# Norm and router interleaved with the last output tiles, and a shorter routing, in a two-layer trunk with experts

### Which function is being tuned?

```python
xf = xt.astype(jnp.float32)                       # the normed rows, 1024 x 1024
p_group = softmax(xf @ w_group + b_group)         # 4 groups
g_w, g_idx = lax.top_k(p_group, 1)
sub_logits = einsum('td,gde->tge', xf, w_sub) + b_sub   # 4 x 8 experts
chosen = take_along_axis(sub_logits, g_idx[:, :, None], axis=1)[:, 0]
s_w, s_idx = lax.top_k(softmax(chosen), 2)
gate = g_w * (s_w / sum(s_w))
expert = g_idx * 8 + s_idx
# each expert runs blocks of 128 of its rows, exact, no row dropped
hid = silu(xblk @ w1[e]) * (xblk @ w3[e])         # 1024 -> 512
y   = hid @ w2[e]                                 # 512 -> 1024, times gate, summed per row
```

### What was edited?

In the last head and the last slice pair, the output product of tile t is followed on TensorE by the logits of tile t-2 and the transposes of tile t-1; VectorE and ScalarE follow tile by tile. The logits come out with rows on partitions, in 40 columns with the group columns padded to eight. For this the last head and the last slice pair are written out behind their loops, the last head turns output rows through one PSUM bank in place of two, the norm's ring of rows moves into two of the four weight buffers, and the router's weights are loaded by SP. Ranks come from one accumulating group of matmuls; overflow tables are made only if there is such a block; row lists of the first blocks are released ahead of gates, counts and scatter lists. The meetings around routing go.

```diff
+def leave_step(pe, m, s, layer, t, groups):
+    if t == 0:
+        pe.wait_ge(s.pj_act, groups + 2)
+    if t >= 2:
+        leave_logits(pe, m, s, layer, t - 2)
+    if t >= 1:
+        leave_turn(pe, m, s, layer, t - 1)
+    if t == TILES - 1:
+        leave_logits(pe, m, s, layer, t - 1)
+        leave_turn(pe, m, s, layer, t)
+        leave_logits(pe, m, s, layer, t)
+def leave_turn(pe, m, s, layer, t):
+    n = 1 + 2 * layer
+    pe.wait_ge(s.h, n * TILES + t + 1)
+    pe.wait_ge(s.n_lo, n * TILES + t + 2)
+    rows = m.hr[:, t % H_RING, :].rearrange("p (n c) -> p c n", c=DC)
+    for c in range(DC):
+        last = pe.transpose(m.turned[:, c * P:(c + 1) * P], rows[:, c, :], m.ident[:])
+    last.then_inc(s.n_tr, 1)
+def leave_logits(pe, m, s, layer, t):
...
+    pe.wait_ge(s.n_lo, (1 + 2 * layer) * TILES + t + 3)
...
+    for c in range(DC):
+        last = three(pe, m.ps[1][:, at:at + RP], m.ht_hi[:, c, cols], m.ht_lo[:, c, cols],
+                     r.hi[:, c, :], r.lo[:, c, :], c == 0, c == DC - 1)
 def heads_pe(pe, m, s):          # output tiles of a head
         for t in range(TILES):
-            if t + 1 < TILES:
+            if t + 1 < TILES and not last_head:
                 turn(t + 1)
             pe.wait_ge(s.ot_lo, h * TILES + t + 3)
             out_tile(pe, m, s, h * TILES + t, t, lambda c, part: ot[part][:, t, c * P:(c + 1) * P])
+            if last_head:
+                if t + 1 < TILES:
+                    turn(t + 1)
+                leave_step(pe, m, s, 0, t, GROUPS_AT_V)
 def heads_act(act, m, s):
+            if last and 1 <= t <= TILES:
+                leave_std(act, m, s, 0, HEADS, t - 1)
             if last and t >= 2:
-                next_std(act, m, s, 1, HEADS, t - 2, m.dec[:].rearrange("p t k -> p (t k)"))
+                leave_hi(act, m, s, 0, t - 2)
 def heads_dve(dve, m, s, step):
+            if last and 4 <= t:
+                leave_lo(dve, m, s, 0, t - 4)
+            if last and 3 <= t <= TILES + 2:
+                leave_scale(dve, m, s, 0, t - 3, step)
 def slice_(i, b, last):          # layer 1, VectorE
+        if last:
+            router_split(dve, m, s, 1, step)
+        for t in range(TILES + 2 if last else TILES):
+            if last and t >= 2:
+                leave_lo(dve, m, s, 1, t - 2)
+            if last and 1 <= t <= TILES:
+                leave_scale(dve, m, s, 1, t - 1, step)
+            if t < TILES:
+                add_rows(dve, m, s, i * (2 * TILES) + (HEADS + b) * TILES + t, t)
 def sp_program(sp, m, s, d):
+    sp.wait_ge(s.kd, HEADS)
+    route_load(sp, m, s, d, 0)
     sp_experts(sp, m, s, d, 0)
...
+    sp.wait_ge(s.mix_full, SLICES * 4)
+    route_load(sp, m, s, d, 1)
     sp_experts(sp, m, s, d, 1)
 def route_pe(pe, m, s, layer):
+    last = pe.matmul(base[:, 0:T_AT], m.before[:], flat, start=True, stop=False)
+    for t in range(TILES - 1):
+        after = TILES - 1 - t
+        last = pe.matmul(base[:, (t + 1) * EXPERTS:T_AT].rearrange("p (u e) -> p u e", e=EXPERTS), m.ones[:],
+                         m.emask[:, t:t + 1, :].to_broadcast([P, after, EXPERTS]), start=False, stop=(t == TILES - 2))
...
 def route_dve(dve, m, s, layer, step):
-    for t in range(TILES):
-        step(dve.tensor_tensor(m.pre[:, t + 1, :], m.pre[:, t, :], m.ps[0][:, t * EXPERTS:(t + 1) * EXPERTS], ALU.add))
...
+    dve.tensor_tensor(m.tok_idx[:, 0:EXPERTS], m.tok[:], base[:, T_AT + EXPERTS:T_AT + 2 * EXPERTS], ALU.add).then_inc(s.routed, 1)
...
+    dve.tensor_copy(m.ov_tab[:, OV:OV + 1], m.ovf[:, OV:OV + 1]).then_inc(s.routed, 1)
...
+def overflow_route_dve(dve, m, s, layer):     # only in the branch blocks > 0
...
 def pe_program, act_program, dve_program, pool_program:
-    meet(s, pe, 3, 2)
-    meet(s, pe, 3, 3)
-    meet(s, pe, 3, 4)
-    meet(s, pe, 3, 5)
-    meet(s, pe, 3, 6)
```

More of the change, by code:

```diff
@@ L234, in memory, with router @@
     m.ws = put("ws", [P, SG, P])
[L237 to L244, removed]
+    def router(at_end):
+        r = Names()
+        r.raw = put("r_raw", [P, DC, RP])
+        r.hi = put("r_hi", [P, DC, RP], F32R)
+        r.lo = put("r_lo", [P, DC, RP], F32R)
+        r.bias = put("r_bias", [P, RP])
+        assert at[0] <= at_end
+        return r
+    m.hr = m.raw[:, 2:4, :].rearrange("p a (b n) -> p (a b) n", n=D)
+    at[0] = after_ht
+    m.router = [router(after_ht + 4 * TILES * DK)]
+    at[0] = region
+    m.xg = put("xg", [P, 2, D])
+    m.xt_hi = put("xt_hi", [P, 2, DC, P], F32R)
+    m.xt_lo = put("xt_lo", [P, 2, DC, P], F32R)
+    m.sil = put("sil", [P, FF])
+    m.hid = put("hid", [P, FF])
+    m.hidt_hi = put("hidt_hi", [P, FF], F32R)
+    m.hidt_lo = put("hidt_lo", [P, FF], F32R)
+    m.y = put("y", [P, 2, D])
+    m.tok_col = put("tok_col", [P, 2, 8], U32)
+    m.dst_col = put("dst_col", [P, 2, 8], U32)
+    m.w_hi += [put(f"w_hi{k}", [P, PIECE], F32R) for k in range(SPLIT, MOE_SPLIT)]
+    m.w_lo += [put(f"w_lo{k}", [P, PIECE], F32R) for k in range(SPLIT, MOE_SPLIT)]
+    m.rowoh = put("rowoh", [P, TOP * TILES, P], BF16)
+    m.cv = put("cv", [P, TOP * TILES, 2, CV], BF16)
+    m.pick = put("pick", [P, TOP * TILES, EXPERTS])
+    m.eoh = put("eoh", [P, TOP * TILES, EXPERTS], BF16)
+    m.router.append(router(after_v_s))
+    m.logit = put("logit", [P, TILES, RP])
     m.gmax = put("gmax", [P, TILES, 8])
@@ L367, in semaphores @@
         "router_in", "router_hi", "router_lo", "route_product", "route_exp")]
-    s.r_tr, s.r_copied = sem("logits_turned"), sem("logits_copied")
+    s.planes = sem("row_base_planes")
+    s.ov_tabs = [sem(f"overflow_tables{k}") for k in range(2)]
     s.masked = sem("route_one_hot")
@@ L595, in tile_scale, with leave_std, leave_hi, leave_scale @@
     dve.scalar_tensor_tensor(out, m.x[:, t, :], m.rstd[:, t:t + 1], m.gain[:], ALU.mult, ALU.mult).then_inc(done, 1)
[L598 to L606, removed]
+def leave_std(act, m, s, layer, products, t):
+    act.wait_ge(s.y_used, (products - 1) * TILES + t + 1 + 2)
+    tile_std(act, m, s, 1 + 2 * layer, t, m.junk[layer][:])
+def leave_hi(act, m, s, layer, t):
+    act.wait_ge(s.n_tr, (1 + 2 * layer) * TILES + t + 3)
+    act.activation(m.ht_hi[:, :, t * P:(t + 1) * P], m.turned[:].rearrange("p (c n) -> p c n", c=DC),
+                   ACT.Copy).then_inc(s.n_hi, 1)
+def leave_scale(dve, m, s, layer, t, step):
+    n = 1 + 2 * layer
+    dve.wait_ge(s.h_free, layer * TILES + t + 1)
+    if t >= H_RING:
+        dve.wait_ge(s.n_tr, n * TILES + t - H_RING + 3)
+    tile_scale(dve, m, s, n, t, m.hr[:, t % H_RING, :], s.h, step)
+def leave_lo(dve, m, s, layer, t):
+    dve.wait_ge(s.n_hi, (1 + 2 * layer) * TILES + t + 1)
+    cols = slice(t * P, (t + 1) * P)
+    dve.tensor_tensor(m.ht_lo[:, :, cols], m.turned[:].rearrange("p (c n) -> p c n", c=DC),
+                      m.ht_hi[:, :, cols].bitcast(F32), ALU.subtract).then_inc(s.n_lo, 1)
+def leave_turn(pe, m, s, layer, t):
+    n = 1 + 2 * layer
+    pe.wait_ge(s.h, n * TILES + t + 1)
[5 more added lines that the diff above has]
+def leave_logits(pe, m, s, layer, t):
+    r = m.router[layer]
+    if t == 0:
+        pe.wait_ge(s.r_lo, layer + 1)
+    pe.wait_ge(s.n_lo, (1 + 2 * layer) * TILES + t + 3)
+    at = t * RP
+    cols = slice(t * P, (t + 1) * P)
+    for c in range(DC):
+        last = three(pe, m.ps[1][:, at:at + RP], m.ht_hi[:, c, cols], m.ht_lo[:, c, cols],
+                     r.hi[:, c, :], r.lo[:, c, :], c == 0, c == DC - 1)
+    if t == TILES - 1:
+        last.then_inc(s.r_mm, 1)
+def norm_dve(dve, m, s, n, step, between=None):
+    for t in range(TILES + 2):
+        if t < TILES:
             if t >= H_RING:
@@ L783, in heads_pe, with head @@
 def heads_pe(pe, m, s):
-    with pe.Fori(0, HEADS) as h:
+    def head(h, last_head):
         w = [m.w_hi, m.w_lo]
@@ L896, in heads_act, with heads_dve, head @@
     head(HEADS - 1, True)
-def heads_dve(dve, m, s):
-    def head(h):
+def heads_dve(dve, m, s, step):
+    def head(h, last):
         dve.wait_ge(s.head_in, h * 32 + 32)
@@ L926, in head @@
         dve.wait_ge(s.head_step, h * 2 + 2)
-        for t in range(TILES + 2):
+        if last:
+            router_split(dve, m, s, 0, step)
+        for t in range(TILES + 4 if last else TILES + 2):
             if t == 1:
@@ L1006, in sgu_pe, with pair @@
     gt = [m.gt_hi, m.gt_lo]
-    with pe.Fori(0, SLICES // 2) as i:
+    def pair(i, final):
         for b in range(2):
@@ L1031, in sgu_pe @@
                          lambda c, part: gt[part][:, c, t * P:(t + 1) * P])
+                if final and b == 1:
+                    if t == 2:
+                        pe.wait_ge(s.mix_used, SLICES * 4 + 2)
+                    leave_step(pe, m, s, 1, t, GROUPS_AT_U + SLICES * 4)
+    with pe.Fori(0, SLICES // 2 - 1) as i:
+        pair(i, False)
+    pair(SLICES // 2 - 1, True)
 def sgu_act(act, m, s):
@@ L1056, in slice_ @@
         if last:
-            for t in range(TILES):
-                next_std(act, m, s, 3, HEADS + SLICES, t, m.v_s[:, 0:D // SLICE, :].rearrange("p t n -> p (t n)"))
```

(137 more changed lines are left out.)

293 lines of the change are left out of this document (119 added, 174 removed).

### What does the profiler show before the change?

One profiled execution on the slowest core, in us unless ns is written; L12 is line 12 of the kernel. 1 busy time (PEld: TensorE's weight loads), 2 busy tenths in 40 slices (PEclk: granted clock), 3 DMA queues, 4 the chain that ended last, 5 costly groups with the idle time before them and its releaser, 6 DMA issues.

```text
span 2542.5 us, 33022 instructions
## 1 busy us (share of the span) xinstructions
PE 2300.3 (90%) x11868; PEld 1903.6 (75%) x11868; DVE 1644.6 (65%) x1557; ACT 1274.2 (50%) x1252; POOL 517.6 (20%) x420
## 2 busy tenths in 40 slices
PE   5899999966999999997899899999849999999991
PEld 3678788844887788885899788888628787888880
DVE  5242423367888888886632465565568888888885
ACT  5332222334777778775422212111327777778772
POOL 1000000001332334331100222222012232333321
PEclk8899999977999999998899999999869999999995
DMA  4302101035999999998432222122229999999985
GB/s 146 102 18 76 43 33 55 22 102 186 367 368 363 366 376 375 373 376 296 148 133 80 90 71 70 54 91 65 83 82 351 375 373 369 367 373 376 369 325 205
DMA packets 136335, 539.81 MB, mean 212 GB/s; under 512 B 29824, under 2 KB 62592, under 8 KB 85600
## 3 DMA queue, kind: packets, MB, share of 16 engines
q1 hardware_dynamic: 91392, 448.82, 47.8%
q0 software_dynamic: 33920, 90.06, 10.0%
q10 hardware_dynamic: 10976, 0.33, 0.2%
HBM read 516.07 MB, written 56.62 MB: 225 GB/s over the span
## 4 chain that ended last, share of the span: by engine, by line
PE 64%; DMA 13%; DVE 11%; ACT 6%; issue 5%; ACTq 1%; POOLq 0%; POOL 0%; DVEq 0%; SPq 0%
PE ps_pj L437 14%; PE ps_pj L439 13%; PE ps_pj L438 13%; DMA raw<-in_moe_w_dram 10%; PE ps_tr L437 6%; PE ps_tr L439 6%; PE ps_tr L438 6%; ACT w_hi L405 3%; DVE w_lo L411 3%; PE ps_tr L1344 1%; PE ps_aux L1023 1%; PE ps_tr L823 1%; DVE ht_lo L616 1%; PE ps_aux L816 1%; DVE x_sb L1649 1%
## 5 line engine op out<-in xcount | busy, mean ns | idle before, releaser
L411 DVE TENSOR_TENSOR w_lo<-raw,w_hi 128x2048 fp32r<-128x2048 f32 x424 | 972.5, 2297 | 291.4 <-ACT w_hi L405 288.8
L405 ACT ACTIVATE w_hi<-raw 128x2048 fp32r<-128x2048 f32 x424 | 813.1, 1918 | 397.3 <-DMA raw<-in_moe_w_dram 159.6
L437 PE MATMUL ps_pj<-w_hi,xt_hi 128*128 128x512 f32 x1024 | 412.2, 403 | 5.1 <-DVE xt_lo L1391 4.7
L439 PE MATMUL ps_pj<-w_hi,xt_lo 128*128 128x512 f32 x1024 | 406.2, 397 | 0.0
L438 PE MATMUL ps_pj<-w_lo,xt_hi 128*128 128x512 f32 x1024 | 405.3, 396 | 0.0
L437 PE MATMUL ps_pj<-w_hi,ht_hi 128*128 128x256 f32 x1024 | 294.5, 288 | 2.8 <-ACT v_out L1040 2.8
L439 PE MATMUL ps_pj<-w_hi,ht_lo 128*128 128x256 f32 x1024 | 289.0, 282 | 0.0
L438 PE MATMUL ps_pj<-w_lo,ht_hi 128*128 128x256 f32 x1024 | 288.9, 282 | 0.0
L437 PEld LDWEIGHTS ps_pj<-w_hi,xt_hi 128*128 128x128 f32 x1024 | 194.1, 190 | 49.9 <-DVE xt_lo L1391 5.5
L439 PEld LDWEIGHTS ps_pj<-w_hi,xt_lo 128*128 128x128 f32 x1024 | 193.2, 189 | 46.8
L438 PEld LDWEIGHTS ps_pj<-w_lo,xt_hi 128*128 128x128 f32 x1024 | 193.7, 189 | 43.7
(11 more groups left out here) (277 smaller groups left out, 3320.1 us busy)
## 6 DMA issues: line engine op xcount, KB each, us to landing
raw<-in_moe_w_dram SPq DMA_DIRECT2D x384, 1024.0 KB
raw<-in_sgu_w_in_dram SPq DMA_DIRECT2D x16, 1024.0 KB
raw<-in_gla_w_in_dram SPq DMA_DIRECT2D x8, 1024.0 KB
h_rows<-h POOLq DMA_DIRECT2D x16, 512.0 KB, 3.1
half<-y_rows POOLq DMA_DIRECT2D x16, 512.0 KB, 4.7
v_rows<-v_out POOLq DMA_DIRECT2D x8, 1024.0 KB, 5.1
raw<-in_sgu_w_out_dram SPq DMA_DIRECT2D x8, 1024.0 KB
v_s<-v_rows POOLq DMA_DIRECT2D x8, 1024.0 KB, 5.9
```

Source lines behind the costliest of these rows:

```text
L405: act.activation(m.w_hi[b % ring][:], m.raw[:, b % RAW, :], ACT.Copy).then_inc(st.hi, 1)
L411: dve.tensor_tensor(m.w_lo[b % ring][:], m.raw[:, b % RAW, :], m.w_hi[b % ring][:].bitcast(F32), ALU.subtract).then_inc(st.split, 1)
L437: pe.matmul(out, hi_l, hi_r, start=first, stop=False)
L439: return pe.matmul(out, lo_l, hi_r, start=False, stop=last)
```

### How fast was the old version?

| | |
|---|---|
| median of three runs | 2548.27 us (2547.48 to 2550.72) |
| profiled execution, its own time | 2544.14 us |
| span of the profile | 2542.5 us |
| mean granted clock of TensorE | 0.952 |
| TensorE / VectorE / ScalarE busy | 90% / 65% / 50% |
| chain that ended last | PE 64%, DMA 13%, DVE 11%, ACT 6%, issue 5% |

### What did the forecast say?

Experts were taken as bound by their weights, so time won before them reaches the end nearly whole. Net -3 and -6 us for the two layers, with 2 more from fewer meetings, made about -11: 2537 us, range 2515 to 2558.

### What happened to the run time?

Run time went up by 0.68%.

The changed kernel takes 2564.16 us (median of six runs, 2560.02 to 2572.08); the kernel before, in as many runs beside it, 2547.73 us (2545.89 to 2550.72). The ratio is 1.0068 with a 95% interval of 1.0054 to 1.0081: slower by 0.7%, some 16 us. The profiled execution took 2563.9 us, its span is 2562.2 us, and the mean granted clock of TensorE 0.939 where it was 0.952.

The account below looks back on a forecast made before the run.

Parts of the forecast that it names:

- The routing: Logits to first expert transpose, each layer: 35 us become about 20, 15 us less per layer.
- The step in layer 0: First layer's interleaved loop: a serial step of nearly 9 us, some 73 us to the last logit against 61, 12 lost.
- A slower outcome: First interleave: gaps drop the clock to 0.5, a step becomes about 14 us, time 2575 us; slower had chance 0.20.
- Layer 1: Second layer's interleave: ScalarE and VectorE alternate at about 7 us a step, VectorE awaits router weights; 8 to 9 us lost.
- the meetings of the engines: Fewer meetings between engines were to give 2 us more.

### Why was the prediction wrong?

The prediction was 2537 us, 11 us faster. The kernel became about 16 us slower, because the interleaving cost 55 us and the rest of the change gave back only 40. Of the 55 us the largest share that the runs set apart is TensorE's low granted clock in layer 0, 24 us of its stretch; a late start in layer 1 is 8; what is left no run sets apart. With the interleaving alone undone, and the new routing kept, the kernel took 2508.57 us: 40 us below the kernel before (ratio 0.9828, 0.9801 to 0.9855).

**The routing** was right. From logits to the first expert transposes 35 us were to become 20, 15 less per layer; it became 18.8 and 19.5 us, 16.7 and 15.8 less. It reached the end: with the interleaving undone the span fell by 35.5 us, and the two routings were 32.7 us shorter.

**The step in layer 0** failed. The loop's step on TensorE (the output product of one tile, the turning of the next output rows, the wait for the low half of the norm, the logits and the transposes of earlier tiles) was said to take nearly 9 us, and the stretch from the first output product to the logits 73 us. The parts were nearly right (24 logit matmuls at 0.11 us are 2.6 us, not the 2.4 counted), but each was priced at full clock. In the trace a full step takes 13.7 us and the stretch 105.5 us where it had been 62.3, at a granted clock of 0.65. That the clock is a cause, and not the chain between the engines alone, was shown by giving TensorE more to do: with 18 idle-filling matmuls per step the stretch fell to 93.4 us at 0.78, and with the narrow logit matmuls replaced by wide ones as well (layer 0 then routing by partial logits) the clock stayed at 1.0 through the loop's steady steps, a step took 8.8 us, the stretch 81.4 us and the kernel 2544.76 us. So the price "nearly 9 us" holds at full clock, and the kernel did not get it. Of the 43 us lost in this stretch 24 come back with the clock. The other 19, for which 12 had been allowed, remain with the serial order: in the kernel with the gap filled and the matmuls widened, the loop takes 64.6 us, and the last two tiles, for which there is no output product left to hide behind, another 16.8 us at a granted clock of 0.71. Eight steps of nearly 9 us make up almost all of the 73, so this end had hardly been counted.

**A slower outcome** had been named as the strongest rival: gaps in layer 0's loop that drop the clock to 0.5, a step of about 14 us, 2575 us in all. Four of the steps came out so (13.7 us), the first three shorter (5.8 to 10.8). The time came out lower: layer 0's stretch lost 43 us, where 5 us more in each of eight steps, with the 12 already counted, would make 52; the routing won a little more; and 12 us came from stretches outside the interleaving and the routing. Against that stand 12 us more than counted in layer 1. What was wrong was to make it the exception. The trace of before had shown, in the stretch that the interleaving takes apart, a granted clock of 0.56 with norm and transposes at work; mixing that work into the output tiles could carry the low clock into them as well as lift it, and it did the former. The gaps alone were also too little as a reason. With the gap left and wide matmuls the stretch was 85.9 us at a granted clock of 0.84, with the gap filled and narrow ones 93.4 at 0.78: the 24 matmuls of 40 columns cost more clock than the 2 us gap. The Trainium skill (page "TensorE: Matmul & The Clock Gate", section "HAM oscillation — how this bites in real kernels") describes a loop of few matmuls per step that loses the clock in each step, and puts it on its waits for DMA. The trace agrees that the clock swings within a step (logit matmuls start 0.11 us apart at first and then 0.21), with 0.54 to 0.67 in most windows of 10 us. The wait here is one of 2.06 us for VectorE, and with it filled the clock still stood at 0.83; there the measurement decides.

**Layer 1** was to lose 8 to 9 us and lost 21. The late start was foreseen, but on the wrong engine: VectorE's wait for the router's weights was named. With VectorE splitting those weights only before the loop's third pass, nothing was won (2568.31 us). What held the loop was ScalarE, which splits the first expert weight piece before the first norm, and waited 7.9 us for it, as its load stood behind the router's loads in SP's order. With the expert pieces issued first as well, the wait was gone and the stretch 72.1 us in place of 80.4; the kernel's time of 2559.32 us is too near the 2564.16 to show it by itself. The rest is the loop itself, 62 us at a granted clock of 0.77 where 7 us a step, 56 in all, had been counted.

**Left open.** The stretch from the first experts to the interleaved part of layer 1 is 10.5 us shorter after the change, of which 4 us lie in the experts' part and 6 in the gating's. With the interleaving undone it is 4.2 us shorter. No run separates this; the prediction had 2 us for the meetings of the engines that the change removes, and no more. Nor did a run test what the clock costs in layer 1's loop, or shorten the chain that leaves layer 0's stretch 19 us longer than the old one with the gap filled and the matmuls widened.

### What carries over to other kernels?

Price a TensorE step at the clock that it will be granted, not at full clock: before work with narrow matmuls and waits is mixed into a dense run of wide ones, read the granted clock of both stretches, and work out the step at either level. A loop that overlaps tiles has an end where nothing is left to overlap, and that end is a term of its own. A change made of two parts with separate landmarks can hide a large gain behind a larger loss; here undoing one part turned 16 us lost into 40 us won. Where an engine runs in order, a load that is only reordered can hold back a step that doesn't use it, as here the first norm by 7.9 us.

### What was not expected of the hardware?

- TensorE can show as busy nearly all the time and still be granted a low clock: busy 9.54 of 10 us at 0.54, and 9.93 of 10 us at 0.83, where the loop holds matmuls of 40 columns; with those of 192 columns in their place, 9.93 of 10 us at 1.00. By what measure the clock is granted, these runs do not show.
- A matmul of 40 columns with a weight load of its own costs here as much as one of 192 with its own: at full clock they start 0.11 us apart (541.74, 541.85, 541.97), twenty of 192 columns 0.115 us apart (2.29 us from 541.97 to 544.26). At half clock those of 40 columns start 0.21 us apart. The Trainium skill (page "TensorE: Matmul & The Clock Gate", section "LDWEIGHTS (loading the stationary operand)") puts the time of a weight load, in ns, at its columns divided by 1.2; for 128 columns that is an estimate of 107 ns. The pace in the trace agrees at full clock, though the record of one load there lasts 190 ns. At half clock the pace is twice the page's, and there the measurement decides.
